# Expert gate and up of an MoE decoder step: 1024 columns at a time instead of 512

### What is the reference?

```python
D_MODEL = 1024; N_EXPERTS = 8; TOP_K = 2; D_FF_EXPERT = 3584

def swiglu(h, w_gate, w_up, w_down):
    return (jax.nn.silu(h @ w_gate) * (h @ w_up)) @ w_down

def moe_swiglu(h, router_w, w_gate, w_up, w_down):
    logits = (h @ router_w).astype(jnp.float32)
    top_val, top_idx = lax.top_k(logits, TOP_K)
    gates = jax.nn.softmax(top_val, axis=-1)
    combine = jnp.sum(jax.nn.one_hot(top_idx, N_EXPERTS) * gates[..., None], axis=-2)
    y = jnp.zeros_like(h)
    for e in range(N_EXPERTS):
        y = y + combine[..., e:e + 1] * swiglu(h, w_gate[e], w_up[e], w_down[e])
    return y
```

### What does the change do?

Steps are taken in groups (0,1), (2,3), (4,5), (6). Gate and up of a group of two are made for 1024 columns at once, gate into banks 2 and 3, up into banks 0 and 1. A chunk of gate or up then holds 256 rows of 1024 columns (runs of 4 KB) instead of 512 rows of 512 columns (runs of 2 KB). The transposes of a group's two steps follow one another, into banks 6 and 7, and those of the next item's rows follow the transposes of steps 4 and 5. The number and shapes of matmuls, transposes, silus and products are the same.

```diff
+        GROUPS = [(0, 1), (2, 3), (4, 5), (6,)]
         ORDER = []
-        for f in range(MSTEPS):
-            ORDER += [("gate", f, 0), ("gate", f, 1), ("up", f, 0), ("up", f, 1)]
-            ORDER += [("down", f - 1, 0), ("down", f - 1, 1)] if f >= 1 else []
-        ORDER += [("down", MSTEPS - 1, 0), ("down", MSTEPS - 1, 1)]
+        for p, steps_of in enumerate(GROUPS):
+            ORDER += [(kind, p, part) for kind in ("gate", "up") for part in range(2 * len(steps_of))]
+            ORDER += [("down", f, part) for f in (GROUPS[p - 1] if p else ()) for part in range(2)]
+        ORDER += [("down", f, part) for f in GROUPS[-1] for part in range(2)]
...
-                        src = w[0, bass.ds(e, 1), half * 512:half * 512 + 512, f * FW:(f + 1) * FW]\
+                        n = len(GROUPS[f]) * FW
+                        rows = D * FW // (2 * n)
+                        src = w[0, bass.ds(e, 1), half * rows:(half + 1) * rows, f * 2 * FW:f * 2 * FW + n]\
...
-                    last = turn(PB[k // 4][:, (k % 4) * SLOT:(k % 4 + 1) * SLOT], XG[0:SLOT, k * P:(k + 1) * P],
+                    last = turn(PB[1 + 2 * (k // 4)][:, (k % 4) * SLOT:(k % 4 + 1) * SLOT], XG[0:SLOT, k * P:(k + 1) * P],
...
-                def hidden(kind, f):
+                def hidden(kind, p):
...
-                    out = PB[2 if kind == "gate" else 3]
-                    for half in range(2):
-                        c = PLACE[(kind, f, half)]
+                    n = len(GROUPS[p])
+                    per = 2 * FW * P // (n * FW) * 2 // P
+                    for part in range(2 * n):
+                        c = PLACE[(kind, p, part)]
                         landed(c)
-                        w = expert_chunk(c).rearrange("p (k n) -> p k n", n=FW)
-                        for kk in range(4):
-                            k = 4 * half + kk
-                            for s in range(STRIPS):
-                                x = XE[:, k, strip(s)]
-                                a = mm(out[strip(s), 0:FM], x, w[:, kk, 0:FM], start=(k == 0), stop=(k == DK - 1))
-                                b = mm(out[strip(3), s * P:(s + 1) * P], x, w[:, kk, FM:FW],
-                                       start=(k == 0 and s == 0), stop=(k == DK - 1 and s == STRIPS - 1))
+                        w = expert_chunk(c).rearrange("p (k n) -> p k n", n=n * FW)
+                        for kk in range(per):
+                            k = per * part + kk
+                            for i in range(n):
+                                out = PB[(2 if kind == "gate" else 0) + i]
+                                for s in range(STRIPS):
+                                    x = XE[:, k, strip(s)]
+                                    a = mm(out[strip(s), 0:FM], x, w[:, kk, i * FW:i * FW + FM],
+                                           start=(k == 0), stop=(k == DK - 1))
+                                    b = mm(out[strip(3), s * P:(s + 1) * P], x, w[:, kk, i * FW + FM:(i + 1) * FW],
+                                           start=(k == 0 and s == 0), stop=(k == DK - 1 and s == STRIPS - 1))
...
-                def turn_hidden(f):
-                    pe.wait_ge(s_ac, it * MSTEPS + f + 1)
-                    for j in range(3):
-                        last = turn(PB[6][:, j * P:(j + 1) * P], AC[:, f % 2, j * P:(j + 1) * P], ident)
-                    last.then_inc(s_at, 1)
+                def turn_hidden(p):
+                    for i, f in enumerate(GROUPS[p]):
+                        pe.wait_ge(s_ac, it * MSTEPS + f + 1)
+                        for j in range(3):
+                            last = turn(PB[6 + i][:, j * P:(j + 1) * P], AC[:, f % 2, j * P:(j + 1) * P], ident)
+                        last.then_inc(s_at, 1)
...
-                for f in range(MSTEPS):
-                    hidden("gate", f)
-                    if f >= 1:
-                        turn_hidden(f - 1)
-                    hidden("up", f)
-                    if f == 4:
+                last_group = len(GROUPS) - 1
+                for p in range(len(GROUPS)):
+                    hidden("gate", p)
+                    if p >= 1:
+                        turn_hidden(p - 1)
+                    if p == last_group:
                         turn_in(it + 1)
-                    if f >= 1:
-                        project_down(f - 1, 0)
-                        if f == MSTEPS - 1:
-                            turn_hidden(f)
-                        project_down(f - 1, 1)
-                project_down(MSTEPS - 1, 0)
-                project_down(MSTEPS - 1, 1)
+                    hidden("up", p)
+                    for f in GROUPS[p - 1] if p else ():
+                        project_down(f, 0)
+                        project_down(f, 1)
+                        if p == last_group and f == GROUPS[p - 1][0]:
+                            turn_hidden(p)
+                for f in GROUPS[last_group]:
+                    project_down(f, 0)
+                    project_down(f, 1)
```

More of the change, by code:

```diff
@@ L402, in size, with hidden_done @@
             return 2 * 512 if q in (C_DOWN + 5, C_DOWN + 11) else CW
+        GROUPS = [(0, 1), (2, 3), (4, 5), (6,)]
         ORDER = []
-        for f in range(MSTEPS):
-            ORDER += [("gate", f, 0), ("gate", f, 1), ("up", f, 0), ("up", f, 1)]
-            ORDER += [("down", f - 1, 0), ("down", f - 1, 1)] if f >= 1 else []
-        ORDER += [("down", MSTEPS - 1, 0), ("down", MSTEPS - 1, 1)]
+        for p, steps_of in enumerate(GROUPS):
+            ORDER += [(kind, p, part) for kind in ("gate", "up") for part in range(2 * len(steps_of))]
+            ORDER += [("down", f, part) for f in (GROUPS[p - 1] if p else ()) for part in range(2)]
+        ORDER += [("down", f, part) for f in GROUPS[-1] for part in range(2)]
+        assert len(ORDER) == MCH
         PLACE = {key: c for c, key in enumerate(ORDER)}
+        HIDDEN_TO = [len([1 for kind, _, _ in ORDER[0:c + 1] if kind != "down"]) for c in range(MCH)]
+        def hidden_done(kind, p):
+            return 4 * HIDDEN_TO[PLACE[(kind, p, 2 * len(GROUPS[p]) - 1)]]
         X_FIRST = MRING - 1
@@ L450, in through @@
             kind, f, half = ORDER[c]
-            return {"gate": (s_mm, 4 * (4 * f + half + 1), 4 * MHID), "up": (s_mm, 4 * (4 * f + half + 3), 4 * MHID),
-                    "down": (s_dn, 4 * (2 * f + half + 1), 4 * MDN)}[kind]
+            if kind == "down":
+                return s_dn, 4 * (2 * f + half + 1), 4 * MDN
+            return s_mm, 4 * HIDDEN_TO[c], 4 * MHID
         @block.sync
@@ L1224, in _ @@
             for t in range(NT):
-                last = turn(PB[7][:, t * P:t * P + TOK[t]], OL[0:TOK[t], t, :], ident[0:TOK[t], 0:TOK[t]])
+                last = turn(PB[5][:, t * P:t * P + TOK[t]], OL[0:TOK[t], t, :], ident[0:TOK[t], 0:TOK[t]])
             last.then_inc(s_turn, 1)
@@ L1236, in strip @@
                     return slice(32 * s, 32 * s + 32)
-                def hidden(kind, f):
+                def hidden(kind, p):
                     if kind == "gate":
-                        if f == 0:
+                        if p == 0:
                             pe.wait_ge(s_xe, it * 2 + 2)
                         else:
-                            pe.wait_ge(s_si, it * MSTEPS + f)
-                    out = PB[2 if kind == "gate" else 3]
-                    for half in range(2):
-                        c = PLACE[(kind, f, half)]
-                        landed(c)
-                        w = expert_chunk(c).rearrange("p (k n) -> p k n", n=FW)
-                        for kk in range(4):
-                            k = 4 * half + kk
-                            for s in range(STRIPS):
-                                x = XE[:, k, strip(s)]
-                                a = mm(out[strip(s), 0:FM], x, w[:, kk, 0:FM], start=(k == 0), stop=(k == DK - 1))
-                                b = mm(out[strip(3), s * P:(s + 1) * P], x, w[:, kk, FM:FW],
-                                       start=(k == 0 and s == 0), stop=(k == DK - 1 and s == STRIPS - 1))
-                                if kk == 3:
-                                    a.then_inc(s_mm, 1)
-                        b.then_inc(s_mm, 1)
@@ L1261, in turn_hidden @@
-                def turn_hidden(f):
-                    pe.wait_ge(s_ac, it * MSTEPS + f + 1)
-                    for j in range(3):
-                        last = turn(PB[6][:, j * P:(j + 1) * P], AC[:, f % 2, j * P:(j + 1) * P], ident)
-                    last.then_inc(s_at, 1)
+                            pe.wait_ge(s_si, it * MSTEPS + 2 * p)
+                    n = len(GROUPS[p])
+                    per = 2 * FW * P // (n * FW) * 2 // P
+                    for part in range(2 * n):
+                        c = PLACE[(kind, p, part)]
+                        landed(c)
+                        w = expert_chunk(c).rearrange("p (k n) -> p k n", n=n * FW)
[9 more added lines that the diff above has]
```

(24 more changed lines are left out.)

### Where does the old version spend its time?

How to read it: one execution, slowest core, us unless ns; L and a number is a source line. 1 busy time by engine, 2 the same in 40 slices (tenths; PEclk the granted TensorE clock), 3 DMA queues, 4 the chain that set the end, 5 groups by cost and what they waited for, 6 DMA issues and landing times.

```text
span 1677.4 us, 40950 instructions
## 1 busy us (share of the span) xinstructions
PE 1593.2 (95%) x18491; PEld 1338.0 (80%) x18491; DVE 540.9 (32%) x812; ACT 389.6 (23%) x553; POOL 72.4 (4%) x95
## 2 busy tenths in 40 slices
PE   7999999999998989599999999999999999999998
PEld 6966999999997889487688787786776876886874
DVE  5877566656866773300000000000000000000003
ACT  5444544434454662200100100100101001001000
POOL 2024000000011000100000000000000000000100
PEclk9989999999999999799999999999999999999998
DMA  9534398656586229699999999999999999999990
GB/s 296 189 100 129 99 309 267 208 196 201 176 299 232 93 98 335 223 371 373 355 379 393 353 384 388 361 379 391 360 377 392 340 390 377 351 395 360 371 372 28
DMA packets 236327, 490.23 MB, mean 292 GB/s; under 512 B 8798, under 2 KB 66403, under 8 KB 235890
## 3 DMA queue, kind: packets, MB, share of 16 engines
q1 hardware_dynamic: 226650, 453.29, 74.8%
q0 software_dynamic: 9504, 34.24, 6.0%
HBM read 462.65 MB, written 25.33 MB: 291 GB/s over the span
## 4 chain that ended last, share of the span: by engine, by line
PE 89%; ACT 3%; DVE 3%; issue 3%; DMA 1%; POOL 1%; POOLq 0%; SPq 0%; ACTq 0%; DVEq 0%
PE bank L1254 25%; PE bank L1292 12%; PE bank L1255 11%; PE bank L700 9%; PE bank L701 8%; PE bank L702 8%; PE bank L1285 6%; PE bank L1264 2%; PE bank L847 2%; ACT WH L1338 1%; PE bank L769 1%; DVE WL L1695 1%; PE bank L889 1%; PE bank L1218 0%; PE bank L1047 0%
## 5 line engine op out<-in xcount | busy, mean ns | idle before, releaser
L1254 PE MATMUL bank<-MW,moe_XE 128*32 128x384 f32 x3264 | 374.0, 489 | 0.0
L1255 PE MATMUL bank<-MW,moe_XE 128*32 128x128 f32 x3264 | 369.1, 273 | 0.0
L1255 PEld LDWEIGHTS bank<-MW,moe_XE 128*32 128x32 f32 x3264 | 353.2, 110 | 0.0
L700 PE MATMUL bank<-HH,WH 128*128 128x264 f32 x960 | 279.3, 291 | 2.7 <-DVE HL L1859 1.4
L1254 PE MATMUL bank<-moe_MORE,moe_XE 128*32 128x384 f32 x2112 | 254.9, 513 | 26.4 <-issue 25.4
L701 PE MATMUL bank<-HL,WH 128*128 128x264 f32 x960 | 274.8, 286 | 0.0
L702 PE MATMUL bank<-HH,WL 128*128 128x264 f32 x960 | 274.7, 286 | 0.0
L1255 PE MATMUL bank<-moe_MORE,moe_XE 128*32 128x128 f32 x2112 | 252.7, 283 | 0.0
L1255 PEld LDWEIGHTS bank<-moe_MORE,moe_XE 128*32 128x32 f32 x2112 | 239.3, 115 | 2.9
L1254 PEld LDWEIGHTS bank<-MW,moe_XE 128*32 128x32 f32 x3264 | 216.2, 108 | 17.4 <-issue 17.4
L1695 DVE TENSOR_TENSOR WL<-ring,WH 128x2048 fp32r<-128x2048 f32 (+1 forms) x79 | 182.8, 2315 | 120.0 <-ACT WH L1338 120.0
(11 more groups left out here) (354 smaller groups left out, 1627.1 us busy)
## 6 DMA issues: line engine op xcount, KB each, us to landing
MW<-in_moe_w_down SPq DMA_DIRECT2D x80, 1024.0 KB, 9.4
MW<-in_moe_w_up SPq DMA_DIRECT2D x72, 1024.0 KB, 10.1
MW<-in_moe_w_gate SPq DMA_DIRECT2D x64, 1024.0 KB, 9.7
moe_MORE<-in_moe_w_gate SPq DMA_DIRECT2D x48, 1024.0 KB, 9.0
moe_MORE<-in_moe_w_up SPq DMA_DIRECT2D x40, 1024.0 KB, 10.4
moe_MORE<-in_moe_w_down SPq DMA_DIRECT2D x32, 1024.0 KB, 7.7
ring<-in_w_in_odd SPq DMA_DIRECT2D x24, 1024.0 KB, 5.2
ring<-in_ffn_w_gate SPq DMA_DIRECT2D x11, 1024.0 KB, 7.6
```

What stands on the lines that cost most here:

```text
L700: mm(out, lh, rh, start=start, stop=False)
L1254: a = mm(out[strip(s), 0:FM], x, w[:, kk, 0:FM], start=(k == 0), stop=(k == DK - 1))
L1255: b = mm(out[strip(3), s * P:(s + 1) * P], x, w[:, kk, FM:FW], start=(k == 0 and s == 0), stop=(k == DK - 1 and s == STRIPS - 1))
```

### How long did it take before?

| what | value |
|---|---|
| profiled execution | 1679.1 us, span 1677.4 us |
| TensorE matmul busy | 1593.2 us (95%) |
| chain that ended last | PE 89%; ACT 3%; DVE 3%; issue 3%; DMA 1% |
| lines 1254 and 1255 (gate and up) in that chain | 25% and 11% |
| lines 1285 and 1292 (down) in that chain | 6% and 12% |
| line 1264 (transposes of the hidden rows) in that chain | 2% |
| bytes moved | 490.23 MB, mean 292 GB/s |
| weight chunk, issue to landing, median | gate 9.7 us, up 10.1 us, down 9.4 us (into the first nine slots) |

### Did it help?

Change in run time: -1.1%.

The kernel after takes 1661.99 us (median of 4 runs, 1658.86 to 1662.29), the kernel before 1679.39 us in the same comparison: 17.4 us less, a ratio of 0.9893 with a 95% interval of 0.9876 to 0.9911. The profiled execution is the fastest of the four (1658.86 us), so its span is 20.2 us shorter than the span before, a little more than the medians say.

A forecast was written before the change was run, and what follows sets the result against it. The prediction took TensorE to bound the expert stage, transfers close behind. Four visits fewer an item at 0.42 us gave 1.7 us, times 8 items 13.5 us, all on the path: 1665.5 us, range 1659 to 1674.

The forecast's parts named there:

- TensorE sets the pace, the transfers follow.: Expert stage: TensorE busy for all of 15 us at full clock, queue at 393 GB/s, 324 where TensorE is slow.
- Nothing is gained in the matmuls; what is removed are visits.: Matmuls keep number and shapes; TensorE's visits to transposes between matmul streams fall from eight to four an item.
- A visit costs 0.42 us whatever is transposed in it, so 13.5 us.: Each visit: about 0.33 us before the first transpose, 0.1 after the last; four fewer an item, 8 items, 13.5 us.
- second sign: Silu spacing in the kernel before: a step takes 16.25 us, one with the next rows' visit 17.22, 0.97 more.
- The 4 KB runs alone save nothing while TensorE leads.: Expert weight transfers: longer runs gain nothing alone, but the faster step needs 398 GB/s, a little above the 393 seen.
- The pause absorbs a small deficit, no new wait appears.: Ring of 14 and each item's starting pause cover the transfers' deficit; silu, product and copy hide behind a 10 us stream.

### Why was the prediction right in its time, and by which steps?

The change took 17.4 us off (1679.4 to 1662.0 us), and two causes share it about evenly: four visits to the transposes fewer in each item, and a shorter, faster start of each item, which comes from the 4 KB runs. With the visits split again the kernel took 1668.5 us, with the 2 KB runs put back 1670.2 us, with both 1680.4 us, the time before.

- "TensorE sets the pace, the transfers follow." Right. In the kernel after, the queue waits 460.9 us for gate and up matmuls, and with only half of each weight chunk transferred the time between two pairs of silus stayed at 32.21 us.
- "Nothing is gained in the matmuls; what is removed are visits." Right inside an item. The kernels with four and with eight visits, otherwise alike (4 KB runs in both), differ there by 1.19 us an item: 103.26 and 104.45 us from the first silus to YT, the first copy of the item's result.
- "A visit costs 0.42 us whatever is transposed in it, so 13.5 us." This term was mis-sized: it is 0.30 us (1.19 / 4), so 1.19 x 8 = 9.5 us. The forecast took all of the 0.33 us between the last matmul row before the transposes (1109.86) and the first transpose (1110.19) as lost. But that row stands for two matmuls, and in a running stream matmuls of this shape follow one another about every 0.11 us, so 0.22 us of the gap was the stream's own time, by estimate. The 0.97 us that the silus show for the visit of the next rows, which the forecast took for a second sign, hold eight transposes and don't tell the changing over from them. In the kernel after, the visit is seen with six transposes:

```profile
1117.33 0.38 PE L1270 MATMUL bank<-MW,moe_XE 128*32 128x128 f32 x2
1117.66 0.87 PE L1280 MATMUL bank<-C,moe_AC 128*128 128x128 f32 x6
1118.47 0.51 PE L1268 MATMUL bank<-MW,moe_XE 128*32 128x384 f32 x1
```

From the first transpose to the next matmul it is 0.81 us for six and 0.47 for three (1110.19 to 1110.66 before), so a transpose takes 0.11 us and 0.14 remain after them. With 0.11 us ahead of them, about 0.25 us is fixed, an estimate near the measured 0.30.

- "The 4 KB runs alone save nothing while TensorE leads." This step failed. With eight visits kept the 4 KB runs were worth 11.9 us (1680.4 to 1668.5), with four visits 8.2 (1670.2 to 1662.0). The forecast looked at the steady stretch, where they are indeed worth nothing. The one place in an item where TensorE stands still, the return of the loop, it used only as a place where the transfers catch up, not as one that could get shorter. There the seven pauses were 26.7 us in all with 2 KB runs and 17.4 with 4 KB (eight visits), 27.0 and 21.9 (four visits). A shorter pause also leaves TensorE at the full clock more often. In these single traces the lower level lasted 34.1 and 17.1 us in all with eight visits, 20.5 and 13.6 us with four.
- "The pause absorbs a small deficit, no new wait appears." Right: TensorE's waits in the stage are the same seven as before and shorter, and behind a pause the transfers had caught up so far that none moved from 1056.5 to 1057.5 us in the kernel after (0 GB/s).

The forecast of 1665.5 us was near the measured time because its two errors were of opposite sign: 4 us too much for the visits, about 8 us missing for the starts. That it came so near is luck; that it fell in its range rests on the visits for about half of the gain.

What the pause is. In the pause of the kernel before at 1057 us the trace has one transfer of the instruction queue (packets, MB, share of 16 engines in the stretch 1057.3 to 1058.0):

```profile
q8 instruction: 1, 0.02, 9.2%
```

That is about 16 KB in 0.092 x 0.7 x 16 = 1.0 us of one engine. The trace doesn't say for whom this queue (q8) fetches; what ties it to TensorE is the timing below. The Trainium skill, "Runtime: NRT & Kernel Launch", section "Instruction fetch mechanics", says that a taken branch whose target is outside what the engine holds forces a DMA fetch of the target page before execution goes on. This trace agrees: the fetch runs on the same engines as the weights, and with half of the weights the pause fell from 2.8 to 3.5 us to 1.6 to 2.1. Every pause has such a transfer of 16 KB in it or just ahead of it, and in 41 of the 42 pauses of the six traces the next matmul starts 1.6 to 1.8 us after this transfer ends (in the last, 1.25 us).

What shortens the pause can be read off the same transfers: they start sooner. Counted from the end of the last matmul, the instruction transfer starts 0.83 us later on average in the kernel before and 0.38 in the kernel after. With eight visits it is 1.03 us later with 2 KB runs and 0.24 us earlier with 4 KB, and with four visits and 2 KB 1.06 us later. It takes 1.0 to 1.1 us on average in all of these. With half of the weights it starts 1.17 us before the matmuls end.

Why it starts sooner with longer runs is argued and not shown. The same engines move more in the same time, as the hardware queue's row shows for 1080 to 1600 us of the kernel before, and then of the kernel after (packets, MB, share):

```profile
q1 hardware_dynamic: 80199, 191.49, 99.4%
```

```profile
q1 hardware_dynamic: 55956, 195.67, 98.9%
```

That is 2.6% less engine time for each MB (99.4 / 191.49 against 98.9 / 195.67). Engines that are nearly full then have less waiting in them when the loop turns. It fits that the median gate chunk into the first nine slots landed after 7.9 us in place of 9.7, up after 9.6 in place of 10.1. Two things stay open. One is why the pauses with 4 KB runs were shorter with eight visits (17.4 us) than with four (21.9), each in a single trace. This would fit that the two parts of the change don't quite add up (10.2 and 11.9 us alone, 18.4 together), but the four runs with eight visits and 4 KB lie between 1664.57 and 1672.57 us, so that this gap of 3.7 us isn't clear of the noise. The other is why the clock fell at one start and not at another. The length of the pause doesn't decide it alone: with eight visits and 4 KB runs it fell after a pause of 2.25 us, and with four visits and 2 KB runs it stayed up after one of 3.79.

### What carries over to other kernels?

When one engine is busy throughout and the transfers run near full beside it, look for the few places where that engine stops, such as the return of a loop: cheaper transfers can pay there even if no data is ever late. Group small operations of another shape in one visit, but price the visit from the period of the whole loop with one visit more or less; a gap between merged rows holds the running time of the last operation.

### What did the runs show that was not expected?

- TensorE's pause at the loop's return took 2.3 to 3.9 us with the transfer engines full and 1.6 to 2.1 us with them 65% busy; it ended 1.6 to 1.8 us after a 16 KB transfer of the instruction queue had ended, in 41 of 42 cases.
- One wait of 0.74 us inside an item, with eight visits and 4 KB runs, ended 1.56 us after such a transfer too, so TensorE may wait for a late one away from the loop's return as well; this is one case, and argued from its timing alone.
- Before the change the pauses at the loop's return were 25.4 us in all, 1.5% of the time.
- Shorter pauses gave more through the clock behind them than by themselves: of the 9.4 us that the starts gave, 3.5 were pause and the rest, 5.9, fits the clock. In the first 3.8 us after one pause 41 matmuls ran at a mean granted clock of 0.57, in 4.0 us after another 76 at 1.00.
- Apart from those starts an item's time repeats to about 0.1 us: first silus to the next rows' copy took 86.96 to 87.08 us in all eight items of the kernel after.
